# Eight casts of cached memory keys in layer one start at later places of a two-layer decoder trunk

## What was changed

The eight casts of layer one were tied to the value projections (r1) of half A's retention chunks 0 to 7. Now they are tied to eight of the 21 units that follow: the transposes of the normalised chunks (r5) 0 to 8 of A, the four convolution units of S and the eight of A. The rule `where[n * 21 // 8]` picks places 0, 2, 5, 7, 10, 13, 15 and 18: r5 of the chunks 0, 2, 5 and 7, the second convolution unit of S, and the first, third and sixth of A. The first layer's first load of a cast block still waits until all eight have landed.

```diff
@@ -505,7 +505,7 @@
     at = {}
     spots = {("T", 0): [i for i, u in enumerate(ORDER) if u[0] == "f" and u[1] == 0 and u[2] in (3, 4, 5, 6, 7)],
              ("T", 1): [i for i, u in enumerate(ORDER) if u[0] == "f" and u[1] == 2 and u[2] in (3, 4, 5, 6, 7)],
-             ("CK", 0): [i for i, u in enumerate(ORDER) if u[0] == "r1" and u[1] == 0 and u[2] == "A" and u[3] < 8],
+             ("CK", 0): [i for i, u in enumerate(ORDER) if u[0] in ("r5", "c") and u[1] == 0 and u[2] in ("A", "S")],
              ("CK", 1): [i for i, u in enumerate(ORDER) if u[0] == "f" and u[1] == 3]}
     for (k, l), where in spots.items():
         js = range(5) if k == "T" else [b for b in range(16) if from_cast(("CK", l, b))]
```

## The program it belongs to

```python
def trunk_layer(x, pos, conv_buf, ret_s, mem_k, mem_v, ...):
    x = x + 0.5 * swiglu(rmsnorm(x, g_ffn1), w1a, w3a, w2a)
    h = rmsnorm(x, g_mix)
    c_a, c_g, r_q, r_k, r_v, r_g = jnp.split(h @ w_in, cuts, axis=-1)
    conv_out, new_buf = conv_mixer(c_a, c_g, conv_buf, conv_w, ...)      # depthwise, 31 taps
    ret_out, new_s = retention_mixer(r_q, r_k, r_v, r_g, pos, ret_s, ret_gn_g)
    x = x + jnp.concatenate([conv_out, ret_out], axis=-1) @ w_out
    x = x + cross_attn(rmsnorm(x, g_ca), mem_k, mem_v, w_cq, w_co)
    x = x + 0.5 * swiglu(rmsnorm(x, g_ffn2), w1b, w3b, w2b)
    return x, new_buf, new_s
# the sample group calls it with mem_k = cache_mem_k[l] of shape (128, 256, 4, 256), the prompt group with
# keys and values projected from mem_prompt
```

## Baseline

| | before |
|---|---|
| time, median of 3 | 3960.8 us (3952.35 to 4414.86) |
| the profiled execution | 3952.95 us |
| its span on the slowest core (4) | 3951.1 us |
| spans of the 8 cores | 3932.7 to 3951.1 us |
| TensorE busy | 3852.2 us, 97% |
| VectorE busy | 1996.1 us, 51% |
| ScalarE busy | 1131.4 us, 29% |
| GpSimd busy | 313.7 us, 8% |
| GpSimd's DMA queue | 305.43 MB, 48.0% of 16 engines |
| SyncE's DMA queue | 114.18 MB, 10.6% |
| mean granted clock of TensorE, core 4 | 0.986 |

### One profiled run, no edit

The page is one execution under the profiler, slowest core; times in us unless marked ns, Lnnn a source line. Parts: engine busy times, 40 slices in busy tenths (PEclk is TensorE's granted clock), DMA queues, the critical chain, the costliest instruction groups (busy, mean ns, idle before and its releaser), DMA issues.

```text
span 3951.1 us, 65996 instructions; the slowest of 8 cores (3932.7 to 3951.1 us)
## 1 busy us (share of the span) xinstructions
PE 3852.2 (97%) x23536; PEld 2151.3 (54%) x23536; DVE 1996.1 (51%) x3976; ACT 1131.4 (29%) x2133; POOL 313.7 (8%) x538
## 2 busy tenths in 40 slices
PE   7999989999999999999999999999999999999998
PEld 4666545555555666566654454454445566564443
DVE  3444556553455566544454655544445566435344
ACT  3121422145431123233332211343324221442112
POOL 0000011000000100100000101000000001000000
PEclk9999999999999999999999999999999999999999
DMA  7777676847844456867756247734665437332443
GB/s 153 154 149 133 78 111 123 196 87 144 149 79 75 86 89 146 135 104 109 114 87 75 52 94 153 142 65 103 136 141 96 68 56 158 61 65 58 76 90 100
DMA packets 169528, 423.81 MB, mean 107 GB/s; under 512 B 82592, under 2 KB 93600, under 8 KB 150816
## 3 DMA queue, kind: packets, MB, share of 16 engines
q0 software_dynamic: 78752, 305.43, 48.0%
q1 hardware_dynamic: 90464, 114.18, 10.6%
HBM read 696.26 MB, written 65.92 MB: 193 GB/s over the span
## 4 chain that ended last, share of the span: by engine, by line
PE 93%; DMA 4%; DVE 1%; issue 1%; ACT 1%; POOL 0%; DVEq 0%; SPq 0%; ACTq 0%; POOLq 0%
PE ps L712 45%; PE ps L725 23%; PE ps L937 6%; PE ps L784 6%; PE ps L962 3%; PE ps L773 3%; DMA Ud<-mt 1%; DMA mring<-w_in 1%; PE ps L915 1%; PE ps L883 1%; PE ps L1025 1%; DMA xT<-x 1%; PE ps L698 1%; PE ps L992 1%; PE ps L688 1%; PE ps L1014 1%
## 5 line engine op out<-in xcount | busy, mean ns | idle before, releaser
L712 PE MATMUL ps<-hF,fring 128*128 128x352 bf16 (+2 forms) x10240 | 1890.3, 344 | 15.2 <-DVE hF L1391 13.2
L712 PEld LDWEIGHTS ps<-hF,fring 128*128 128x128 bf16 x10240 | 997.0, 98 | 836.1 <-issue 40.4
L1427 DVE TENSOR_TENSOR gT<-sg,ps 128x512 bf16<-128x512 f32 (+2 forms) x640 | 379.0, 593 | 1272.6 <-PE ps L712 1121.7
L1410 DVE SCALAR_TENSOR_TENSOR xT<-ps,xT 128x384 f32<-128x384 f32 (+2 forms) x1440 | 843.0, 596 | 314.2 <-PE ps L725 165.0
L725 PE MATMUL ps<-gT,fring 128*128 128x512 bf16 (+2 forms) x5120 | 944.4, 343 | 3.4 <-DVE xT L1410 3.4
L1124 ACT ACTIVATE sg<-ps 128x512 f32<-128x512 f32 (+2 forms) x640 | 332.6, 521 | 1507.7 <-PE ps L712 1501.2
L725 PEld LDWEIGHTS ps<-gT,fring 128*128 128x128 bf16 x5120 | 497.3, 98 | 409.5 <-issue 7.5
L784 PE MATMUL ps<-mring,hM 128*128 128x512 bf16 (+1 forms) x1088 | 255.3, 387 | 13.7 <-DMA mring<-w_in 11.5
L937 PE MATMUL ps<-hM,mring 128*128 128x352 bf16 (+2 forms) x1280 | 232.9, 342 | 0.0
L1072 ACT ACT_TABLE_LOAD x157 | 201.4, 1283 | 2.8
L937 PEld LDWEIGHTS ps<-hM,mring 128*128 128x128 bf16 x1280 | 125.0, 98 | 103.6 <-issue 0.5
(11 more groups left out here) (144 smaller groups left out, 2138.3 us busy)
## 6 DMA issues: line engine op xcount, KB each, us to landing
fring<-w1a POOLq DMA_DIRECT2D x64, 512.0 KB, 7.2
fring<-w3a POOLq DMA_DIRECT2D x64, 512.0 KB, 10.3
fring<-w2a POOLq DMA_DIRECT2D x64, 512.0 KB, 8.0
fring<-w1b POOLq DMA_DIRECT2D x64, 512.0 KB, 6.4
fring<-w3b POOLq DMA_DIRECT2D x64, 512.0 KB, 8.8
fring<-w2b POOLq DMA_DIRECT2D x64, 512.0 KB, 7.0
mring<-Td SPq DMA_DIRECT2D x26, 1024.0 KB, 6.8
mring<-w_in POOLq DMA_DIRECT2D x24, 1024.0 KB, 12.1
```

Source lines behind the costliest of these rows:

```text
L712: q = mm(PF[key][:, 0:w], lhsT=self.wk(dd)[:, k, c0:c0 + 128], rhs=hF[:, k, o:o + w], start=(k == 0), stop=(k == 7))
L1410: q = stt(out=xT[:, dc, x0:x0 + w], in0=P[key][:, 0:w], scalar=scale, in1=xT[:, dc, x0:x0 + w], op0=ALU.mult, op1=ALU.add)
L1427: tt_(out=self.gT[:, fc, o:o + w], in0=self.sg[n % 2][:, 0:w], in1=PF[key][:, 0:w], op=ALU.mult).then_inc(*T.up("gT", (s, g, fc, t), frees ...
```

## Measured

About level: a run takes 0.42% more time than it did.

The change makes the kernel slower by 0.42%: the ratio to the kernel before is 1.0042, with a 95% interval from 1.0024 to 1.0060, about 17 us. The comparable executions took 3968.28, 3970.53 and 3972.76 us, against 3945.4 to 3960.8 us in the five of before; in the other four of the seven, one die had a lower granted clock, as happens with any kernel here, so the median of all seven (4038.49 us) is not used.

What follows compares the result with a forecast made beforehand. TensorE, busy 97% of the span, was taken to bound the kernel. A gain of 6 to 11 us less 3 to 10 us of new waits left 2 us (4 more or less) against 3953 to 3961: 3955 us, range 3940 to 3973.

Steps and rivals of the forecast that it cites:

- the size of the loss: At the convolution, four casts of about 10 us each delay its matrices and w_out: 3 to 10 us of new waits.
- a slow clock: After TensorE's stall at 525 to 530 us its clock is at 0.55; removing the stall gives back another 1 us.
- The gain: At the start, without the first cast the GLU's last store to Ud lands 5 to 10 us earlier: 6 to 11 us won.
- The wrong suspect: Late casts hold up matrices, w_out and feed-forward weights in GpSimd's queue, some 10 us each for two or three: 3980 us.

## Review

### Why the prediction was wrong

The change moves eight casts, copies of 2 MB of cached keys from DRAM to DRAM, which GpSimd's queue issues; four of them now leave during the convolution. The prediction had a gain at the start of 6 to 11 us, a loss of 3 to 10 us at the convolution, and so 2 us won: 3955 us. The kernel became 17 us slower.

**The main cause.** Four of the eight casts are now in flight beside the blocks that the convolution is about to use: its matrices and its gathered input, both loaded by SyncE's queue. The matrices then land 22.2 us after their issue instead of 5.9. Before, TensorE stood at most 2.8 us for matrices and input together; now it stands 11.6 to 26.1 us per core. The stretch from the convolution's first matmul to the output projection's grows from 83.0 to 107.6 us on average. With these four casts alone moved, the kernel was slower by 0.50% (0.33 to 0.67%); with all eight moved and none in the convolution it was that of before (ratio 0.9995, 0.9983 to 1.0006). What the casts and the loads compete for, the DMA engines or the DRAM, no run separates.

**The step that failed: the size of the loss.** The prediction named the matrices, said that they come just in time, and that each cast holds the DMA engines for about 10 us. But it did not name the gathered input, and put 3 to 10 us of new waits there, about one cast's worth, for four casts, with no working for the rest. The stretch grew by 24.6 us: about 20 us of waits and about 5 us of slower matmuls behind them (an estimate, what is left of the 24.6). The casts hit two loads, one after the other, so their waits add: 11.2 us for the gathered input and 13.4 us for the matrices on the slowest core; on two other cores both waits are for matrices. The little slack shows where only three casts lie in the convolution, two of them ahead of one load of matrices: TensorE waited 12.2 to 16.7 us for it on all eight cores. Without the first of the four, the one wait for the gathered input was gone (at most 0.5 us).

**What was not counted: the clock.** The prediction charged a slow clock to the stall at the start and none to the new ones. Around the two new stalls of the slowest core the granted clock was at 0.52 and 0.50, and behind each twenty matmuls took 2.29 us instead of 1.28. This agrees with the Trainium skill, "TensorE: Matmul & The Clock Gate", section "What's actually happening", which has the array's clock at half its rate after idleness.

**The gain: the wait went, its worth in time is not settled.** The prediction had the first cast delay the last store of the convolution's gated input (the GLU), on which ScalarE and then TensorE wait, and 6 to 11 us won. The wait does hang on that cast: with the first value projection alone freed of its cast, which left at the next one instead, it was at most 1.6 us on every core, where it had been 9.0 to 13.1 us on four of the eight. That kernel gained 0.19% (0.05 to 0.33%), 7.5 us. But with all eight casts at the transposes this wait was gone too (at most 1.5 us), and the gain was 2 us, not clear of nothing. In the kernel with the change the stretch up to the convolution is 9.0 us shorter on average, and that is not all the cast's: with no cast moved, this stretch came out 6 us shorter in another execution (715.5 against 721.9 us on average of cores 4 to 7). The rest of the kernel is 3.7 us longer, which no run explains.

**The wrong suspect.** For a slow end the prediction had the matrices, the output projection's blocks and the feed-forward weights held up behind the casts in GpSimd's queue. Of these only the matrices came late, and they stand in the other queue, that of SyncE. From 740 to 1300 us no core waited for the output projection's blocks or for feed-forward weights; the issue of the former is tied to the convolution's own progress and moved with it, and they landed in 12.2 to 18.4 us, against 12.8 to 16.9 us before. With GpSimd made to wait at the four late places and nothing moved, the ratio was 1.0000 (0.9981 to 1.0019). The Trainium skill, "DMA: Bandwidth & Descriptors", section "Queues, rings and completion order", says that each DMA engine takes turns between the queues, a whole packet at a time. The traces agree in that a cast from GpSimd's queue made SyncE's loads late; no run here shows the turns themselves.

**Why the change is slower on every core.** The wait at the start was uneven: 9.0 to 13.1 us on four cores, at most 4 us on the others. The new ones hit all eight, and every core's span grew, by 3.2 us (core 4) to 34.4 us (core 3). Core 0, which had 0.4 us of the wait at the start, is 27.0 us longer.

### What to carry to other kernels

A transfer that nobody waits for soon is not free where it is put: it can be paid by the load in flight beside it, so look for what lands just in time there, with slack measured as time to landing against time to first use. Count a wait for each such load that a moved transfer falls on, and add them. A DMA share near one over the stretch of the new place is a warning, even where TensorE waits for nothing yet. Two windows of core 4 before, with TensorE's clock, the DMA share and GB/s as the last three numbers: first the stretch of the transposes, which has a share of 0.70 with five of the old casts in it and where all eight cost nothing that could be measured; then the convolution, which has 0.94 with none, and where four cost 20 us:

```profile
560.00:700.00 140.00, 138.64 (x786) 76.86 (x786) 95.39 (x233) 35.33 (x72) 21.06 (x28) 0.91 0.70 129
720.00:800.00 80.00, 80.00 (x662) 44.22 (x658) 46.09 (x86) 11.57 (x20) 10.43 (x16) 1.00 0.94 189
```

Where a change mends one stall and moves work elsewhere, take the mended part alone: here moving one of the eight casts brought 0.19% by itself.

### What the runs showed of the hardware

A cast can also hold up the issuing of loads, not only their landing. After the change, the eight loads of the convolution's gathered input (Ud; its matrices are Td) were issued over 19.04 us on core 2, where core 4 took 10.70 us before. In the chain of waits of core 2 one such issue is 11.58 us by itself. SyncE's queue in the timeline, before (core 4), after (core 2), and with three casts in the convolution of half A and none in that of the sample group ahead of it (core 4); then the chain, after, core 2:

```profile
741.42 10.70 SPq L1863 DMA_DIRECT2D mring<-Ud  x8
```

```profile
736.10 19.04 SPq L1863 DMA_DIRECT2D mring<-Ud  x8
```

```profile
727.10 10.46 SPq L1863 DMA_DIRECT2D mring<-Ud  x8
```

```profile
738.05 11.58 SPq L1863
754.16 11.80 DMA mring<-Ud
774.32 22.20 DMA mring<-Td
```

Over the eight cores the eight issues took 10.6 to 12.2 us before, 15.7 to 21.8 us after the change, and 10.1 to 12.5 us with the cast ahead of them taken away and the other three left. So it is this one cast that stretches them; on core 2 it had left at 731.51 us, 7 us ahead of the long issue. That the queue was full is likely but only argued: no run measured it by itself.
